# Attention with four residual buffers, gate quarters in one buffer, and loads spread over a head pair

## What was changed

Four buffers `xr` take the place of two, and the load of tile n + 4 is issued where that of n + 2 was. The gates `sg` have one buffer of four quarters in place of two whole ones; each quarter is loaded by itself once GpSimd has used the quarter of the head pair before. In each unit of SyncE's program the partial store with its residual load comes ahead of the other loads. Of the next head pair, the keys stay in unit 0, the queries go to unit 6, the four value loads to units 8, 10, 12 and 14, and the loads of `vcl` one unit later.

```diff
--- before.py
+++ after.py
@@ -179,7 +179,7 @@
     otv = sb("otv", [128, 8, 2, 4, 256], F32)
     ot = [otv[:, 2 * i:2 * i + 2, 0, 3] for i in range(4)]
 
-    vp1, kT, qb, sg = [None] * 2, [None] * 2, [None] * 2, [None] * 2
+    vp1, kT, qb = [None] * 2, [None] * 2, [None] * 2
     pos[0] = LN_END
     xrt = [sb(f"xrt{i}", [128, 512], F32) for i in range(10)]
     pos[0] = LN_END
@@ -194,11 +194,11 @@
     MB = lambda hp: mixb[:, (hp + 4) % 8]
     pos[0] = A0
     tot = [[sb(f"tot{i}_{h}", [128, 512], F32) for h in range(2)] for i in range(3)]
-    xr = [sb("xr0", [128, 512], F32), None]
+    xr = [sb("xr0", [128, 512], F32)]
     lnr = [sb("lnr0", [128, 512], F32), None]
     assert pos[0] <= R2, pos[0] - R2
     pos[0] = R2 + 32768
-    xr[1] = sb("xr1", [128, 512], F32)
+    xr.append(sb("xr1", [128, 512], F32))
     assert pos[0] <= LN_END
     pos[0] = SB_BASE
     xrh = [sb(f"xrh{i}", [128, 512], F32) for i in range(10)]
@@ -207,8 +207,9 @@
     qb[1] = sb("qb1", [128, 4, 4, 128], BF16)
     vp1[1] = sb("vp1_1", [128, 17, 128], BF16)
     vcl = [sb(f"vcl{i}", [128, 13, 128], BF16) for i in range(4)]
-    sg[0] = sb("sg0", [128, 4, 512], BF16)
-    sg[1] = sb("sg1", [128, 4, 512], BF16)
+    sg = sb("sg", [128, 4, 512], BF16)
+    for i in range(2, 4):
+        xr.append(sb(f"xr{i}", [128, 512], F32))
     pt = [sb(f"pt{i}", [128, 1024], BF16) for i in range(4)]
     lnr[1] = sb("lnr1", [128, 512], F32)
     acc = [sb(f"acc{i}", [128, 4, 4, 16, 8], F32) for i in range(2)]
@@ -908,16 +909,19 @@
         e.wait_ge(*T.at("sws0", 6))
         e.wait_ge(*T.at("sws1", 7))
         sp_keys(e, 0)
-        sp_v1(e, 0)
+        sp_queries(e, 0)
+        for g in range(4):
+            sp_v1(e, 0, g)
 
     def sp_keys(e, hp):
         e.dma_start(out=kT[hp % 2][:], in_=kT_s[hp].rearrange("p (g n) -> p g n", g=4)).then_inc(*T.dma(f"kT{hp % 2}", hp))
+
+    def sp_queries(e, hp):
         e.dma_start(out=qb[hp % 2][:], in_=q_s[hp].rearrange("p (g b n) -> p g b n", g=4, b=4)).then_inc(*T.dma(f"qb{hp % 2}", hp))
 
-    def sp_v1(e, hp):
-        for g in range(4):
-            e.dma_start(out=vp1[hp % 2][32 * g:32 * g + 32], in_=v_s[hp, g, 480:1024, :].rearrange("(i x) e -> x i e", x=32)
-                        ).then_inc(*T.dma(f"vp{hp % 2}_{g}", hp))
+    def sp_v1(e, hp, g):
+        e.dma_start(out=vp1[hp % 2][32 * g:32 * g + 32], in_=v_s[hp, g, 480:1024, :].rearrange("(i x) e -> x i e", x=32)
+                    ).then_inc(*T.dma(f"vp{hp % 2}_{g}", hp))
 
     def sp_vc(e, n):
         hp, g = n // 4, n % 4
@@ -926,40 +930,46 @@
         e.dma_start(out=vcl[i][:, 5:13].rearrange("p (s b) e -> p s (b e)", s=2),
                     in_=v_s[hp, g].rearrange("(s j b) e -> j s (b e)", s=2, b=4)).then_inc(*T.dma(f"vd{i}", n))
 
-    def sp_sg(e, hp):
-        if hp >= 2:
-            e.wait_ge(*T.at("ginv", (hp - 2, 3)))
-        e.dma_start(out=sg[hp % 2][:], in_=sg_s[hp].rearrange("p (g n) -> p g n", g=4)).then_inc(*T.dma(f"sg{hp % 2}", hp))
+    def sp_sg(e, hp, g):
+        if hp:
+            e.wait_ge(*T.at("ginv", (hp - 1, g)))
+        e.dma_start(out=sg[:, g, :], in_=sg_s[hp][:, 512 * g:512 * g + 512]).then_inc(*T.dma(f"sg{g}", hp))
 
     def sp_attn(e):
         e.wait_ge(*T.at("gproj", ("gate", 7, 3)))
         for n in range(4):
             sp_vc(e, n)
-        sp_sg(e, 0)
+        for g in range(4):
+            sp_sg(e, 0, g)
         sp_keys(e, 1)
-        sp_v1(e, 1)
-        sp_sg(e, 1)
+        sp_queries(e, 1)
+        for g in range(4):
+            sp_v1(e, 1, g)
         for it in range(NIT):
             hp, i = it // 24, it % 24
+            for n in range(48):
+                if part_at(n) == it:
+                    sp_part(e, n)
             if 1 <= hp < 7:
                 if i == 0:
                     e.wait_ge(*T.at("S", 24 * hp - 1))
                     sp_keys(e, hp + 1)
-                if i == 10:
-                    sp_sg(e, hp + 1)
-            if 1 <= hp < 7 and i == 0:
-                e.wait_ge(*T.at("O", 24 * (hp - 1) + 7))
-                sp_v1(e, hp + 1)
-            if hp < 7 and i in (14, 18, 22):
-                g = (i - 14) // 4
+                if i == 6:
+                    sp_queries(e, hp + 1)
+                if i in (8, 10, 12, 14):
+                    e.wait_ge(*T.at("O", 24 * (hp - 1) + 7))
+                    sp_v1(e, hp + 1, (i - 8) // 2)
+            if hp and i in (4, 8):
+                sp_sg(e, hp, 2 + (i - 4) // 4)
+            if hp < 7 and i in (20, 23):
+                sp_sg(e, hp + 1, (i - 20) // 3)
+            if hp < 7 and i in (15, 19, 23):
+                g = (i - 15) // 4
                 e.wait_ge(*T.at("O", 24 * hp + 8 + 4 * g + 3))
                 sp_vc(e, 4 * hp + 4 + g)
-            if hp and i == 2:
+            if hp and i == 3:
                 e.wait_ge(*T.at("O", 24 * hp - 1))
                 sp_vc(e, 4 * hp + 3)
-            for n in range(48):
-                if part_at(n) == it:
-                    sp_part(e, n)
             if it == 24 * 7 + 11:
                 e.wait_ge(*T.at("S", 24 * 7 + 7))
                 e.wait_ge(*T.at("O", 24 * 6 + 7))
@@ -988,15 +998,15 @@
 
     def sp_part(e, n):
         if n == 0:
-            sp_parx(e, 0)
-            sp_parx(e, 1)
+            for i in range(4):
+                sp_parx(e, i)
         e.wait_ge(*T.at("pot", n))
-        if n + 2 < 48:
-            sp_parx(e, n + 2)
+        if n + 4 < 48:
+            sp_parx(e, n + 4)
         e.dma_start(out=pair(part_s[n]), in_=ot[n % 4]).then_inc(*T.dma(f"ost{n % 4}", ("p", n)))
 
     def sp_parx(e, n):
-        e.dma_start(out=xr[n % 2][:], in_=rows(xres, n // 16, n % 16)).then_inc(*T.dma(f"xr{n % 2}", n))
+        e.dma_start(out=xr[n % 4][:], in_=rows(xres, n // 16, n % 16)).then_inc(*T.dma(f"xr{n % 4}", n))
 
     def pe_fill(e, a, b):
 
@@ -1041,10 +1051,10 @@
         else:
             n -= 32
             e.wait_ge(*T.at("part", n))
-            e.wait_ge(*T.at(f"xr{n % 2}", n))
+            e.wait_ge(*T.at(f"xr{n % 4}", n))
             if n >= 4:
                 e.wait_ge(*T.at(f"ost{n % 4}", ("p", n - 4)))
-            e.tensor_tensor(out=ot[n % 4], in0=pair(bank(6 + n % 2)), in1=pair(xr[n % 2][:]), op=ALU.add).then_inc(*T.up("pot", n))
+            e.tensor_tensor(out=ot[n % 4], in0=pair(bank(6 + n % 2)), in1=pair(xr[n % 4][:]), op=ALU.add).then_inc(*T.up("pot", n))
 
     def unit(it):
 
@@ -1200,9 +1210,8 @@
     def gate_inverse(e, hp, g):
 
         e.wait_ge(*T.at("inv", (hp, g)))
-        if g == 0:
-            e.wait_ge(*T.at(f"sg{hp % 2}", hp))
-        e.tensor_tensor(out=lnr[g % 2][:], in0=lnr[g % 2][:], in1=sg[hp % 2][:, g, :], op=ALU.mult).then_inc(*T.up("ginv", (hp, g)))
+        e.wait_ge(*T.at(f"sg{g}", hp))
+        e.tensor_tensor(out=lnr[g % 2][:], in0=lnr[g % 2][:], in1=sg[:, g, :], op=ALU.mult).then_inc(*T.up("ginv", (hp, g)))
 
     def dve_mask(e, n):
         e.wait_ge(*T.at("exp", n))
```

## The program it belongs to

```python
h = rms_norm(x, norm_g)                      # x: 4 x 4096 x 2048, f32
z = h @ w_in                                 # 2048 -> 7 x 1024
a_val, a_glu, a_gate, q, k, v, b_gate = split(z)
u = a_val * sigmoid(a_glu)
u = silu(layer_norm(causal_depthwise_conv(u, conv_w, conv_b)))
y_a = (u @ conv_pw_w + conv_pw_b) * silu(a_gate)
q, k = rms_norm(q), rms_norm(k)              # per head, 16 heads of 64
# (window, dilation) in (128, 1), (512, 4), (2048, 16): banded softmax attention,
# the three outputs weighted by their softmax denominators
o = dilated_attention_mixture(q, k, v)
y_b = o * silu(b_gate)
return x + concat(y_a, y_b) @ w_out
```

## The kernel as it stood

| | before |
|---|---|
| Times | 1601.94, 1781.88, 1852.15 us |
| Profiled execution | 1600.78 us; span 1598.9 us (cores 1584.8 to 1598.9 us) |
| TensorE busy | 1538.0 us (96% of the span) |
| VectorE, ScalarE, GpSimd busy | 631.9, 644.4, 317.3 us |
| Chain that ended last | TensorE 86%, DMA 7%, VectorE 3%, SyncE's queue 2% |
| of it, `xr<-xres` loads | 3% |
| `xr<-xres` loads | 48 of 256 KB, 4.4 us in the median from issue to landing |

### Profiler output for the unedited kernel

The page is one execution under the profiler, slowest core; times in us unless marked ns, Lnnn a source line. Parts: engine busy times, 40 slices in busy tenths (PEclk is TensorE's granted clock), DMA queues, the critical chain, the costliest instruction groups (busy, mean ns, idle before and its releaser), DMA issues.

```text
span 1598.9 us, 28241 instructions; the slowest of 8 cores (1584.8 to 1598.9 us)
## 1 busy us (share of the span) xinstructions
PE 1538.0 (96%) x10572; PEld 767.1 (48%) x10572; DVE 631.9 (40%) x847; ACT 644.4 (40%) x959; POOL 317.3 (20%) x212
## 2 busy tenths in 40 slices
PE   3999999999999999999999999999999989899999
PEld 0444444444444444555555444444555545554444
DVE  2413234324411333343334180002887767674224
ACT  2542542542431444022222366413776667672000
POOL 1012430440310001432244000000332223221000
PEclk9999999999999999999999999999999999999999
DMA  9792344144175101335333456843575797875797
GB/s 252 134 223 58 121 136 143 39 138 146 40 126 98 41 27 50 64 84 102 69 64 78 92 113 159 164 92 82 132 156 142 202 233 221 219 227 152 216 281 257
DMA packets 200243, 214.74 MB, mean 134 GB/s; under 512 B 113200, under 2 KB 166960, under 8 KB 194608
## 3 DMA queue, kind: packets, MB, share of 16 engines
q1 hardware_dynamic: 176672, 158.94, 33.7%
q0 software_dynamic: 15664, 39.85, 16.2%
q10 hardware_dynamic: 7776, 14.16, 2.9%
HBM read 189.78 MB, written 62.98 MB: 158 GB/s over the span
## 4 chain that ended last, share of the span: by engine, by line
PE 86%; DMA 7%; DVE 3%; SPq 2%; issue 1%; ACT 1%; DVEq 0%; ACTq 0%
PE PP L696 14%; PE PP L460 14%; PE PP L733 14%; PE PP L480 13%; PE PP L494 7%; PE PP L1264 5%; PE PP L1123 4%; PE PP L1013 4%; DMA xr<-xres 3%; PE PP L1025 3%; PE PP L1084 3%; PE PP L1258 2%; DMA out<-otv 2%; PE PP L714 1%; DMA xp<-xT 1%
## 5 line engine op out<-in xcount | busy, mean ns | idle before, releaser
L460 PE MATMUL PP<-hT,wk 128*128 128x512 bf16 x1024 | 236.1, 385 | 6.8 <-DVE hT L443 6.8
L1159 ACT ACTIVATE pt<-PP 128x1024 bf16<-128x1024 f32 x192 | 195.0, 1023 | 87.9 <-PE PP L1084 87.3
L696 PE MATMUL PP<-hT,ring 128*128 128x416 bf16 x1280 | 229.3, 339 | 0.0
L1212 DVE TENSOR_TENSOR pt<-pt,masks 128x1024 bf16<-128x1024 bf16 x192 | 150.6, 803 | 188.9 <-ACT pt L1159 188.2
L480 PE MATMUL PP<-wv,hT 128*128 128x512 bf16 x1024 | 223.6, 379 | 0.2 <-ACT vst L611 0.2
L733 PE MATMUL PP<-hT,ring 128*128 128x512 bf16 x1024 | 221.5, 379 | 0.0
L696 PEld LDWEIGHTS PP<-hT,ring 128*128 128x128 bf16 x1280 | 125.1, 98 | 100.9
L460 PEld LDWEIGHTS PP<-hT,wk 128*128 128x128 bf16 x1024 | 101.0, 99 | 133.2 <-issue 15.8
L480 PEld LDWEIGHTS PP<-wv,hT 128*128 128x128 bf16 x1024 | 100.0, 98 | 123.4 <-issue 4.1
L733 PEld LDWEIGHTS PP<-hT,ring 128*128 128x128 bf16 x1024 | 100.2, 98 | 120.8
L336 POOL TENSOR_TENSOR wcv<-tapc,half 128x6144 bf16<-128x6144 f32 x8 | 85.0, 10628 | 297.7 <-DMA tapc<-taps 169.6
(11 more groups left out here) (92 smaller groups left out, 1617.1 us busy)
## 6 DMA issues: line engine op xcount, KB each, us to landing
xp<-xT SPq DMA_DIRECT2D x28, 1024.0 KB, 12.9
ring<-wsm POOLq DMA_DIRECT2D x32, 512.0 KB, 8.4
out<-otv SPq DMA_DIRECT2D x64, 256.0 KB, 5.0
xr<-xres SPq DMA_DIRECT2D x48, 256.0 KB, 4.4
part_s<-otv SPq DMA_DIRECT2D x48, 256.0 KB, 4.5
kT_s<-kTo SPq DMA_DIRECT2D x16, 512.0 KB, 2.9
v_s<-vst SPq DMA_DIRECT2D x32, 256.0 KB, 3.5
kT<-kT_s SPq DMA_DIRECT2D x8, 1024.0 KB, 7.9
```

What stands on the lines that cost most here:

```text
L460: m = e.matmul(bank(KB[hp % 4]), lhsT=wk[hp][:, c, :], rhs=hT[:, c, (k % 4) * 512:(k % 4) * 512 + 512], start=(c == 0), stop=(c == 15))
L696: m = e.matmul(bank(b + n % 2)[:, 0:CH], lhsT=w[:, ck, :], rhs=hT[:, ck, CH * k:CH * k + CH], start=(ck == 0), stop=(ck == 15))
L1159: e.activation(out=pt[n % 4][:], in_=PP[n % 2][:], func=AF.Exp, scale=0.125).then_inc(*T.up("exp", n))
L1212: e.tensor_tensor(out=pv, in0=pv, in1=m2, op=ALU.mult).then_inc(*T.up("mask", n))
```

## Timing with the edit

Faster: a run takes 1.3% less time than it did.

| | before | after |
|---|---|---|
| Undisturbed times | 1599.34, 1601.94, 1602.09 us | 1577.43 to 1583.90 us (five) |
| Ratio after to before | | 0.9871, 95% interval 0.9849 to 0.9894 |
| Profiled execution | 1600.78 us, span 1598.9 us | 1581.94 us, span 1580.4 us |
| First to last residual addition | 224.9 us | 204.3 us |
| VectorE waiting for `xr` | 31.2 us | 2.8 us |

The kernel became 1.3% faster. The forecast was 1582 us, beside 1602 before, a ratio of 0.9875, which lies within the interval.

What follows compares the result with a forecast made beforehand. TensorE was taken as the limit in the attention with projection filler, held back mostly by residual loads. From 1602 us, 20 us of recovered waits gave 1582 us, 8 in 10 between 1571 and 1594 us.

Steps and rivals of the forecast that it cites:

- The stage that is paid: Attention with output-projection filler, first to last residual addition: 224.9 us against 193 us at the undisturbed pair rate, 32 us lost.
- The lead against the landing: Residual loads: two buffers lead by 8.2 us at most; four additions, some 16 us, cover a worst landing of 10.4 us.
- The term of 20 us: In the attention, 25 us of VectorE's residual waits go; TensorE feels somewhat less, taken as 20 us.
- The path to TensorE: In the attention, the projection bank stays occupied until VectorE's addition; scores and values run on for a while behind it.
- The share of the three parts: Residual loads issued four additions ahead, placed before their unit's other loads, and those spread; no separate sizes given.
- What might have undone it: SyncE's gate-quarter waits and later landings move the wait to next head pair's values or queries; about 1604 us, no separate chance.

## Review

### Why the prediction was right in its size and wrong in its parts

**The main cause.** The kernel became 1.3% faster (ratio 0.9871, interval 0.9849 to 0.9894) because each residual tile's load is now issued four additions ahead of its use in place of two. With the four buffers alone, and the loads of gates, queries and values left in their bursts, the kernel took 1578.34 us, ratio 0.9858 (0.9841 to 0.9875); the whole change, timed beside it, took 1578.42 us, ratio 0.9861 (0.9842 to 0.9881). VectorE's waits for the residual fell from 31.2 us in 12 waits to 2.8 us in one.

**The stage that is paid: right.** The prediction took the loss from the rate of the pairs with filler matmuls, 32 us between the first and the last residual addition, and looked for the gain there alone. That stretch went from 224.9 to 204.3 us, 20.6 us less; the stretches around it stayed, within the few us by which profiles of one kernel differ.

**The lead against the landing: right in its outcome, incomplete in its working.** The prediction set a lead of 8.2 us "at most", then 16 us, against loads that took up to 10.4 us. After the change the longest took 12.1 us, and only the first addition waited, as forecast, since its load is issued after the same event as before. But 8.2 us is a mean of two periods and not a maximum: the additions before stood 2.4 to 8.1 us apart. And loads of over 8.2 us were not what cost most. Of the 11 waits behind the first, only two were for a load issued over 8.2 us before its addition began; eight, 21.9 of 27.7 us, were for loads that SyncE had issued over 1 us late, up to 5.8 us, because it was still busy with other loads or with the waits before them. One of these landed after 7.26 us and held the addition up for 3.5 us. The prediction names this burst, but gives the late issue no size. With three buffers, some 12 us of lead and so more than the 10.4 us, 11.6 us of waits were left in nine; the ratio was 0.9878 (0.9856 to 0.9901).

**The term of 20 us: right in its sum by luck, wrong in its parts.** The prediction said that of 25 us of VectorE's waits TensorE would get back 20, all as idle time. The 25 us are 31.2 less the 6.01 us that the first load takes; the first wait itself was 3.6 us, and what went away was 28.4 us. Of this TensorE got back only 13.2 us as idle time in the stage (23.2 to 10.0). The other 7.4 us are a term that the prediction did not have: TensorE's clock. TensorE's busy time fell from 202.45 to 195.03 us for the same matmuls, with the mean granted clock up from 0.95 to 0.99. After a stretch of 5 us in which TensorE was busy for 1.94 us, the clock granted in the next one was 0.59 of full speed, and six filler matmuls took 2.67 us in place of 1.40. The Trainium skill, "TensorE: Matmul & The Clock Gate", Part 1, describes a gate that passes fewer clock pulses depending on how busy the engine has been, with the levels 1.2 and 2.4 GHz. This trace agrees, as 2.67 over 1.40 us is a factor of 1.9. The missing clock and too large a share of the waits cancelled each other. The trace of the kernel before had the clock too: it was 0.83 between 1300 and 1320 us.

**The path to TensorE: wrong.** The prediction saw the wait as a projection bank freed too late, that is, a bank of PSUM with a finished tile of the output projection that VectorE had not yet added. TensorE waited for such a bank once, 2.9 us before and 3.0 us after, and that is the first wait, which stays. It lost its time on the value products, which waited 11.6 us for masks and 10.8 us for copies of the accumulators; these stand behind the late addition in VectorE's program order. After, the waits for masks were 6.6 us, and those for the copies were gone. So scores and values did not "run on behind a late bank": the value products were what stopped.

**The share of the three parts: left open by the prediction, and in part implied wrongly.** It counted the residual's place ahead of the other loads, and their spreading, as help beside the lead. The place alone gave nothing, ratio 0.9996 (0.9976 to 1.0015). The spreading, with its gate quarters and order but with two buffers, gave a ratio of 0.9898 (0.9857 to 0.9939): only 4 loads were issued over 1 us late on the slowest core in place of 16, and 15.3 us of waits were left there. So it cures part of the same wait, and the parts don't add: 1.0% by the spreading alone, 1.4% by the lead alone, 1.4% by both. With two buffers a load still landed after 11.39 us, longer than its lead, which no spreading ruled out.

**What might have undone it: did not.** The fear was that SyncE's waits for the gate quarters and denser transfers would move the wait to the values or queries. Between 1180 and 1454 us SyncE waited 10.9 us for gate quarters, 0.7 us of it in the stage, and TensorE waited for no load in the stage. The gates' single buffer cost GpSimd nothing; in the profile after, its gate multiplications waited for ScalarE's inverse alone. The residual's transfers did become slower on the slowest core, 5.9 us in place of 4.4 in the median, while its transfers in the stage ran at 236 GB/s in place of 212; in a second profile of the same kernel the median was 5.0 us. The lead covered it.

What stays open: why the spreading with two buffers still meets loads of over 11 us was not split further between its value loads, the partial stores and the other cores' traffic. The spreading was not tried without the gate quarters either.

### What to carry to other kernels

Set the number of buffers of a small periodic load by its longest landing and by how late its issue can come, and not by the median landing. Here a tile was used every 4.1 us at the undisturbed rate, a load took up to 10.4 us on the slowest core, and its issue came up to 5.8 us late behind other loads of the same queue: two buffers were too few, three nearly enough and four enough. With four, smoothing the other traffic brought nothing more. Look at what stands behind the waiting instruction in the same engine's program, as that is what carries the wait to the engine that counts. Read the granted clock beside the idle time: where it is down after idle stretches of TensorE, removing them gives back more than the idle time, here 7.4 us beside 13.2 us.

### What the runs showed that was not expected

- The clock's share: over a third of the gain in the stage (7.4 of 20.6 us) came from TensorE's granted clock and not from shorter idle time.
- Late issues more than long landings: of the 27.7 us that VectorE waited for the residual behind the first wait, 21.9 us were for loads issued over 1 us after their buffer was free.
- Slower transfers beside a faster kernel: on the slowest core the longest residual load rose from 10.4 to 12.1 us, and DMA's mean share in the stage from 0.77 to 0.91, while the time fell. A second profile of the changed kernel had 10.2 us.
- Waits and time are not seen to be proportional. From 31.2 to 15.3 us of waits the kernel won 1.0%, from 15.3 to 2.8 us only some 0.3% more. But the two intervals (0.9857 to 0.9939 and 0.9849 to 0.9894) overlap, and the slowest core's waits are one sample of eight: with two buffers and spread loads three other cores had 9.7 to 10.9 us.
